# Inverse roots of the norms in nine VectorE operations instead of twelve, with new turn tables for the gate blocks

## What was changed

`rsqrt` makes the inverse root with nine operations instead of twelve. The sum is scaled by a constant in the first operation; after the same integer first guess come one step of a higher order in four operations (square, times value, a quadratic in that product, times the guess) and a Newton step in three. The factor `final` goes into that constant. Four tables and weights get new numbers.

```diff
--- before.py
+++ after.py
@@ -692,10 +692,10 @@
 
 
 
-    WT0 = [1.7, 0.67]
-    FILL1 = [0, 10, 20, 23, 27, 29, 33, 37, 42, 44, 47, 49, 51, 53, 55, 57, 59, 60, 61, 62, 64, 65, 67, 69, 71, 73, 75, 75, 77, 79, 83, 84, 86, 88]
-    FILL2 = [32, 37, 37, 39, 48, 52, 54, 57, 58, 65, 72, 74, 76, 81, 90, 96]
-    WT1, GW, W1N, W1K, W1Q, W1A, W1R = [0.65, 1.0, 5.0], 5, 6.9, 5.0, 5.63, 7.77, 6.0
+    WT0 = [2.26, 0.67]
+    FILL1 = [0, 10, 20, 23, 27, 29, 33, 37, 42, 44, 47, 49, 50, 53, 55, 57, 59, 60, 61, 64, 65, 67, 69, 70, 71, 73, 75, 75, 77, 79, 83, 84, 86, 87]
+    FILL2 = [32, 36, 37, 39, 44, 48, 54, 57, 58, 65, 72, 74, 76, 81, 90, 96]
+    WT1, GW, W1N, W1K, W1Q, W1A, W1R = [0.65, 1.0, 5.0], 5, 6.9, 5.3, 5.63, 7.77, 6.0
     WT2 = [1.0, 1.0, 1.0]
     W2P, W2T, W2B, W2M, W2N, W2K, W2D = 1.0, 2.11, 2.05, 3.99, 2.0, 3.93, 12.0
     WM = [1.0, 1.4]
@@ -2638,27 +2638,29 @@
             return e.scalar_tensor_tensor(out=o, in0=a, scalar=s, in1=b, op0=op0, op1=op1)
 
         def rsqrt(dst, src, scale, eps, w, done, final=1.0, floor=None, out=None):
+
+
             pp = src.shape[0]
             v, t, y = RS[0:pp, 0:w], RS[0:pp, 48:48 + w], RS[0:pp, 96:96 + w]
+            by = float((1024 / 27 / final) ** 2)
             E.wait_ge(rs_end[0])
             if floor is None:
-                ins = ts(v, src, float(scale), float(eps), MUL, ADD)
+                ins = ts(v, src, float(scale * by), float(eps * by), MUL, ADD)
             else:
-                ins = ts(v, src, float(floor), None, MAX)
+                ins = ts(v, src, float(floor), by, MAX, MUL)
             if out is not None:
                 ins.then_inc(out[0])
                 E.wait_ge(out)
             else:
                 E.wait_ge(E.tick(ins))
             E.wait_ge(E.tick(ts(y.bitcast(I32), v.bitcast(I32), -0.5, float(0x5f3759df), MUL, ADD)))
-            for c in (3.0, 12.0):
-                E.wait_ge(E.tick(tt(t, y, y, MUL)))
-                E.wait_ge(E.tick(tt(t, t, v, MUL)))
-                E.wait_ge(E.tick(stt(y, t, c, y, SUB, MUL)))
             E.wait_ge(E.tick(tt(t, y, y, MUL)))
             E.wait_ge(E.tick(tt(t, t, v, MUL)))
-            E.wait_ge(E.tick(ts(t, t, float(-final / 8192.0), float(final * 0.09375), MUL, ADD)))
-            ins = tt(dst, t, y, MUL)
+            E.wait_ge(E.tick(stt(t, t, -10 / 3, t, ADD, MUL)))
+            E.wait_ge(E.tick(stt(y, t, 5.0, y, ADD, MUL)))
+            E.wait_ge(E.tick(stt(t, y, -1.0, y, MUL, MUL)))
+            E.wait_ge(E.tick(tt(t, t, v, MUL)))
+            ins = stt(dst, t, 64 / 3, y, ADD, MUL)
             if done is None:
                 done = E.tick(ins)
             else:
```

## The computation

```python
def rms_norm(x, g):
    x32 = x.astype(jnp.float32)
    y = x32 * lax.rsqrt(jnp.mean(x32 * x32, axis=-1, keepdims=True) + EPS)
    return (y * g.astype(jnp.float32)).astype(x.dtype)
...
def layer_norm(x, g, b):
...
    var = jnp.mean(xc * xc, axis=-1, keepdims=True)
    y = xc * lax.rsqrt(var + EPS) * g.astype(jnp.float32) + b.astype(jnp.float32)
...
    kk = kk / jnp.maximum(jnp.sqrt(jnp.sum(kk * kk, axis=-1, keepdims=True)), 1e-12)
```

## Where the time went without the edit

| quantity | before |
|---|---|
| median of 3 runs | 2932.24 us (2929.31 to 2934.6) |
| the profiled execution, its own time | 2936.82 us |
| its span | 2935.0 us |
| TensorE matmul (PE) busy | 2664.2 us, 91% |
| VectorE (DVE) busy | 2130.3 us, 73% |
| ScalarE (ACT) busy | 1375.5 us, 47% |
| chain that ended last, by engine | PE 66%, DVE 20%, ACT 6%, issue 5%, DMA 2% |
| mean granted TensorE clock | 0.954 |

### One profiled run, no edit

One profiled execution on the slowest core, in us unless ns is written; L12 is line 12 of the kernel. 1 busy time (PEld: TensorE's weight loads), 2 busy tenths in 40 slices (PEclk: granted clock), 3 DMA queues, 4 the chain that ended last, 5 costly groups with the idle time before them and its releaser, 6 DMA issues.

```text
span 2935.0 us, 54336 instructions
## 1 busy us (share of the span) xinstructions
PE 2664.2 (91%) x21600; PEld 2483.2 (85%) x21600; DVE 2130.3 (73%) x3622; ACT 1375.5 (47%) x2043; POOL 144.0 (5%) x117
## 2 busy tenths in 40 slices
PE   7889989998898998899988999899798899999998
PEld 7878989997888998888787999887788788888786
DVE  6888767468876775757565776767556679999887
ACT  4444444443543444342343443433234457677665
POOL 0000000000000000000000000000000000000675
PEclk9999999999999999999889999999899999999999
DMA  5444445544445454331032555330243478898787
GB/s 190 153 140 144 153 135 184 183 147 152 142 126 159 146 189 142 123 116 53 30 136 88 179 182 173 108 109 17 67 142 110 149 261 325 309 326 326 272 288 246
DMA packets 153739, 485.88 MB, mean 166 GB/s; under 512 B 17137, under 2 KB 27761, under 8 KB 153233
## 3 DMA queue, kind: packets, MB, share of 16 engines
q1 hardware_dynamic: 135664, 424.68, 43.4%
q0 software_dynamic: 13872, 54.01, 5.3%
q10 hardware_dynamic: 3952, 3.72, 0.5%
HBM read 481.29 MB, written 1.05 MB: 164 GB/s over the span
## 4 chain that ended last, share of the span: by engine, by line
PE 66%; DVE 20%; ACT 6%; issue 5%; DMA 2%; POOL 0%; DVEq 0%; ACTq 0%; another core or an unknown queue 0%; SPq 0%; POOLq 0%
PE ps L1826 19%; PE ps L1828 18%; PE ps L1827 18%; PE ps L1831 11%; DVE wl L2626 6%; DVE b L2630 3%; DVE b L2638 3%; ACT wh L2297 2%; DVE SC L2638 2%; DVE SC L2630 1%; PE ps L1834 1%; DVE RS L2630 1%; DVE b L2626 1%; DMA wf<-in_moe_up_a,b 1%; ACT b L2307 0%
## 5 line engine op out<-in xcount | busy, mean ns | idle before, releaser
L2626 DVE TENSOR_TENSOR wl<-wf,wh 128x1024 fp32r<-128x1024 f32 (+2 forms) x694 | 812.5, 1199 | 244.9 <-ACT wh L2297 240.4
L1826 PE MATMUL ps<-b,wh 128*128 128x256 f32 x3096 | 895.4, 289 | 104.2 <-DVE wl L2626 54.6
L1828 PE MATMUL ps<-b,wl 128*128 128x256 f32 x3096 | 883.4, 285 | 0.0
L1827 PE MATMUL ps<-b,wh 128*128 128x256 f32 x3096 | 882.5, 285 | 0.0
L2297 ACT ACTIVATE wh<-wf 128x1024 fp32r<-128x1024 f32 (+2 forms) x694 | 696.5, 1033 | 280.8 <-PE ps L1828 235.3
L1826 PEld LDWEIGHTS ps<-b,wh 128*128 128x128 f32 x3096 | 601.6, 194 | 116.2 <-issue 83.0
L1827 PEld LDWEIGHTS ps<-b,wh 128*128 128x128 f32 x3096 | 601.9, 194 | 0.3
L1828 PEld LDWEIGHTS ps<-b,wl 128*128 128x128 f32 x3096 | 600.7, 194 | 0.0
L1826 PE MATMUL ps<-HH,wh 128*128 128x256 f32 x1264 | 376.9, 298 | 22.4 <-DVE wl L2626 22.2
L1827 PE MATMUL ps<-HL,wh 128*128 128x256 f32 x1264 | 363.8, 288 | 0.0
L1828 PE MATMUL ps<-HH,wl 128*128 128x256 f32 x1264 | 363.5, 288 | 0.0
(11 more groups left out here) (228 smaller groups left out, 3236.9 us busy)
## 6 DMA issues: line engine op xcount, KB each, us to landing
wf<-in_w_in_b SPq DMA_DIRECT2D x112, 512.0 KB, 3.9
wf<-in_w_in SPq DMA_DIRECT2D x80, 512.0 KB, 4.2
b<-in_moe_up_a SPq DMA_DIRECT2D x56, 512.0 KB, 5.6
wf<-in_moe_up_a SPq DMA_DIRECT2D x56, 512.0 KB, 5.8
wf<-in_w_ffn_g SPq DMA_DIRECT2D x44, 512.0 KB, 3.6
wf<-in_w_ffn_u SPq DMA_DIRECT2D x44, 512.0 KB, 4.6
b<-in_moe_down SPq DMA_DIRECT2D x40, 512.0 KB, 5.2
wf<-in_moe_down SPq DMA_DIRECT2D x37, 512.0 KB, 5.4
```

Source lines behind the costliest of these rows:

```text
L1826: e.matmul(o, stat[0], mov[0], start=first, stop=False)
L1827: e.matmul(o, stat[0], mov[1], start=False, stop=False)
L1828: return e.matmul(o, stat[1], mov[0], start=False, stop=end)
L2626: e.tensor_tensor(u.wlo, u.buf, u.whi.bitcast(F32), SUB).then_inc(u.lo[0])
```

## Measured

About level: a run takes 0.47% less time than it did.

Beside each other on the chip the kernel before took 2936.47 us (median of 6 runs, 2929.31 to 2942.16) and the changed kernel 2922.61 us (6 runs, 2915.40 to 2927.62). The ratio is 0.9953, with a 95% interval of 0.9932 to 0.9975: 13.9 us less, between 7 and 20. The profiled execution of the changed kernel spans 2925.8 us.

What follows compares the result with a forecast made beforehand. The prediction took TensorE, busy 91% of the span, to bound the kernel. From 2932.2 us it took 6.5 us for waited-for chains and 3.5 us for the others, giving 2922 us, range 2909 to 2937.

Steps and rivals of the forecast that it cites:

- Three operations less are 0.59 us a chain: VectorE's sum-to-root chains: twelve operations take 2.17 us, 0.197 us a step; three fewer save 0.59 us in each chain.
- Eleven chains lie whole on the path, 6.5 us: TensorE waited for a chain's end 11 times, 24.4 us, a whole chain each; gain 11 x 0.59 = 6.5 us.
- Of the other 25 a quarter reaches TensorE, 3.5 us: Some other chains delay ScalarE's and VectorE's work, reaching TensorE later; estimated gain a quarter of their 14.8 us, 3.5 us.
- The moved gate blocks count zero: Tables move 18 gate blocks of 2.8 us; they hide in waits or delay neighbours, zero with some microseconds either way.
- The feared loss of 17 us: Six of the 18 moved blocks land ahead of chains TensorE waits for, giving 2939 us; chance of slower 0.11.

## Looking back

### Why the prediction was right, and where one of its terms was small

The main cause is the shorter chain: with it alone, tables as before, the kernel took 0.9954 of the time before (0.9940 to 0.9969, 13.5 us less), and the whole change 0.9953 (0.9932 to 0.9975, 13.9 us less). Side by side the two took 2922.87 and 2922.55 us. The forecast gain was 10 us, the measured one 13.9. That the forecast of 2922 us lies so close to 2922.61 is in part luck, as it was counted down from 2932.2 us, and the kernel before took 2936.47 us beside the changed one.

- **Three operations less are 0.59 us a chain.** Right: from the first start to the last it went from 2.17 to 1.57 us, at 0.196 us a step as before. The Trainium skill, on the page "VectorE: DVE Perf Modes" (section "The TRN2 errata — SBUF-src ops pay a fixed extra latency per instruction"), says that each VectorE operation that reads SBUF bears a fixed cost of its own. The trace agrees: the operations of the chains take 0.15 to 0.17 us at 1 and at 2 columns and at most 0.185 us at up to 24, so the number of operations sets the length.
- **Eleven chains lie whole on the path, 6.5 us.** Right: TensorE's named waits for the roots fell from 24.4 to 17.7 us with the chain alone, and to 18.0 us with the whole change. They were not a whole chain each, though: eight of them lasted 2.5 to 3.2 us and three only 0.67 to 0.95 us. Those three were still longer than the 0.59 us, so the size held.
- **Of the other 25 a quarter reaches TensorE, 3.5 us.** The direction was right, the size too small (a quarter of the 14.8 us is 3.7 us, too, and not 3.5). With the chain alone, product by product, the waits at all chains got 11.9 us shorter in sum, 6.5 us at the eleven named ones and 5.4 us at the other 25. Four chains, those into the statistics tile, pass on all of their 0.58 us and ten pass on about 0.31 us each; eleven pass on nothing within 6 us behind them. The estimate rested on one chain, all through which TensorE worked. A little over 1 us behind that chain, at 39 us, the step between two products shrank from 0.65 to 0.28 us with the shorter chain: the weight's low half stood behind the chain on VectorE.
- **Why they reach TensorE.** VectorE does the chain and the low halves of the weights in one program, one after the other. A chain beside which TensorE still works delays the next low half, and the wait comes a little later, under the name of that low half. With a chain shorter by 0.58 us a wait of 3.35 us, named for the low half, became 2.77. The Trainium skill's page "DVE: scalar operands, raw-bit mode, write accounting and state across instructions" (section "Flops that outlive an instruction") says: "The DVE's queue is one in-order queue". The trace of the kernel before agrees: at its first chain the low half starts at 37.63 us, as the chain's last operation (0.16 us from 37.55 us on) ends, with no idle time between.
- **How far it goes.** With twelve more operations in each of the 36 chains, 85 us in all, the kernel took 74 us more; with eight waited-out chains left at their length, 28 longer ones (66 us) cost 58 us. In time, longer chains thus cost nearly all of their length. But in their traces only 55 of 71 us more, and 33 of 55, were longer waits of TensorE; the rest was a slower pace of its products, at a mean granted clock of 0.942 and 0.945 against 0.954. Shorter chains gave back 13.9 of 21.6 us (36 x 0.60), about two thirds. At the ten half-gains the traces show what stops the rest: behind the shorter chain the low half waits 0.16 to 0.25 us for ScalarE's high half, and about half of the 0.60 us arrives.
- **The moved gate blocks count zero.** Nothing measured speaks against it for this change: 0.3 us between the kernel with and without them. Their number was short by two: the tables name new turns for seven blocks, not six, in each layer of the first kind, so for 20 in all. The feared loss of 17 us, blocks that land ahead of waited-for chains, did not come. But the tables are not neutral by themselves: with the chains of twelve operations they made the kernel 9 us slower (ratio 1.0030, 1.0014 to 1.0046), at a mean granted clock of 0.945 to 0.950 in ten of twelve runs, against 0.950 to 0.955 in the runs of the kernel before. Nothing shows that they were needed for the gain.

What stays open is the 2 us between the 11.9 us of shorter waits and the 13.9 us of the medians; the interval of 7 to 20 us holds both. Open too is why the same tables cost 9 us beside long chains and nothing that was measured beside short ones, though the mean granted clock is lower with them in both: 0.950 to 0.955 in six runs with short chains and the tables, 0.951 to 0.957 in six without the tables.

### What to carry to other kernels

A short serial chain on an engine that also feeds the bottleneck can cost much of its length even where the bottleneck works all through it: look at what stands behind the chain on the same engine, and at the bottleneck's next wait, which has another name. A chain made longer by a known amount does not tell what shortening it gives back: here 0.87 of the added time arrived and 0.64 of the saved time, and part of the 0.87 was a slower pace of the products and no wait. When a change comes with tables set anew, time it without them too.

### What was not expected of the hardware

Beside the long chains the moved products changed TensorE's waits little (the steps over 0.5 us between its products are 3.6 us longer in sum) and still cost 9 us, most of it (7.9 us in the trace) in the shorter steps, with a mean granted clock of 0.947 against 0.954. A wait made shorter does not always spare the fall of the clock. In the kernel before, TensorE waited 3.35 us behind the chain that starts at 153 us; the products behind that wait start 0.21 us apart, at a granted clock of 0.50 (1.2 GHz). With the chain alone shortened the wait was 2.77 us; the products behind it start 0.12 us apart for less than a microsecond, at 1.00 (2.4 GHz), and then 0.21 us apart at 0.50 as well.
